# Attention of one layer: query rotation with weighted tables, scores in three rounded products, value products one block per job

## The edit

- The query heads are turned without being normalised: the tables hold cos and sin times the gain (four small products ahead), and the inverse root of a row's mean square, times the scale of the scores, becomes the per-row scale of the exponential and of its bias. Keys are turned as before.
- ScalarE copies a result first and squares it second.
- The transposed heads are stored as high and low halves of type fp32r (copy on ScalarE, subtraction on VectorE), and a score is three products.
- Each of the four blocks of a value product goes into a job of its own. Heads 4 to 7 are transposed at jobs 9, 13, 17 and 21.

```diff
--- before.py
+++ after.py
@@ -214,10 +214,10 @@
             ("gla_mask", [P, P], U32), ("gla_gate_up", [P, S]))
         dch = stat[:, 80:104].rearrange("p (b d c) -> p b d c", b=GLA_H, d=2)
         dlog = stat[:, 104:128].rearrange("p (b d c) -> p b d c", b=GLA_H, d=2)
-        qkv, qn, qr, qT, kT, at_tmp, at_pb, at_pT, at_rstd = overlay(
-            ("at_qkv", [P, TT, 1536]), ("at_qn", [P, TT, 1280]), ("at_qr", [P, TT, 1280]), ("at_qT", [P, AT_H, S]),
-            ("at_kT", [P, AT_KV, S]), ("at_tmp", [P, 1024]),
-            ("at_probs", [P, 4, S]), ("at_probs_T", [P, 2, TT, S]), ("at_rstd", [P, 48]))
+        qkv, qn, qr, kT_hi, kT_lo, at_tmp, at_pb, at_pT, at_rstd, at_gain = overlay(
+            ("at_qkv", [P, TT, 1536]), ("at_qn", [P, TT, 1280]), ("at_qr", [P, TT, 1280]), ("at_kT_hi", [P, AT_KV, S], F32R),
+            ("at_kT_lo", [P, AT_KV, S], F32R), ("at_tmp", [P, 1024]),
+            ("at_probs", [P, 4, S]), ("at_probs_T", [P, 2, TT, S]), ("at_rstd", [P, 112]), ("at_gain_turn", [P, 4, TT * 64]))
 
         sb("normed_place", [P, TT, D])
 
...
@@ -1012,7 +1012,7 @@
 
 
             jobs = H * TT
-            for i in range(jobs + LAG + 1):
+            for i in range(jobs + LAG + KT):
                 between(i)
                 if i < jobs:
                     if i >= SC:
@@ -1026,22 +1026,22 @@
                     for kk in range(KT):
                         mm = nc.tensor.transpose(PS[2 + j % 2][:, kk * P:(kk + 1) * P], pbuf[:, j % SC, kk * P:(kk + 1) * P], ident)
                     mm.then_inc(pt_bank, 1)
-                j = i - LAG - 1
-                if j >= 0 and j % TT == TT - 1:
-                    h = j // TT
-                    pe.wait_ge(pt_sbuf, j + 1)
-                    if h >= 2:
-                        pe.wait_ge(oT_lo, h - 1)
-                    for kk in range(KT):
-                        mm = nc.tensor.matmul(PS[4 + h % 2][:, :], value(kk, h), pTbuf[:, h % 2, kk, :], start=(kk == 0), stop=(kk == KT - 1))
-                    mm.then_inc(pv_bank, 1)
+                h, kk = divmod(i - LAG - TT, KT)
+                if 0 <= h < H:
+                    if kk == 0:
+                        pe.wait_ge(pt_sbuf, TT * (h + 1))
+                        if h >= 2:
+                            pe.wait_ge(oT_lo, h - 1)
+                    mm = nc.tensor.matmul(PS[4 + h % 2][:, :], value(kk, h), pTbuf[:, h % 2, kk, :], start=(kk == 0), stop=(kk == KT - 1))
+                    if kk == KT - 1:
+                        mm.then_inc(pv_bank, 1)
             pe.wait_ge(oT_lo, H)
 
-        def act_attend(a, at, H, KT, scale, pbuf, pTbuf, between):
+        def act_attend(a, at, H, KT, scale_of, pbuf, pTbuf, between):
 
             jobs = H * TT
             n = KT * P
-            for i in range(jobs + LAG + 1):
+            for i in range(jobs + LAG + KT):
                 between(i)
                 j = i - LAG
                 if 0 <= j < jobs:
@@ -1056,31 +1056,30 @@
                     if i >= SC:
                         a.wait_ge(pt_bank, i - SC + 1)
                     nc.scalar.activation(pbuf[:, i % SC, 0:n], PS[SC_BANKS[i % SC]][:, 0:n], ACT.Exp, bias=stat[:, 96 + i:97 + i],
-                                         scale=scale, accum_out=stat[:, 128 + i:129 + i]).then_inc(sc_exp, 1)
-                j = i - LAG - 1
-                if j >= 0 and j % TT == TT - 1:
-                    h = j // TT
+                                         scale=scale_of(i), accum_out=stat[:, 128 + i:129 + i]).then_inc(sc_exp, 1)
+                h, kk = divmod(i - LAG - TT, KT)
+                if 0 <= h < H and kk == KT - 1:
                     a.wait_ge(pv_bank, h + 1)
                     nc.scalar.activation(hT_hi[:, h, :], PS[4 + h % 2][:, :], ACT.Copy).then_inc(oT_hi, 1)
 
-        def dve_attend(v, ch, at, H, KT, scale, pbuf):
+        def dve_attend(v, ch, at, H, KT, minus_scale_of, pbuf, between):
 
             jobs = H * TT
             n = KT * P
-            for i in range(jobs + LAG + 2):
+            for i in range(jobs + LAG + KT + 1):
+                between(i)
                 if i < jobs:
                     v.wait_ge(sc_bank, i + 1)
                     ch.link(nc.vector.reduce_max(stat[:, 64 + i:65 + i], PS[SC_BANKS[i % SC]][:, 0:n], AX_X))
-                    nc.vector.tensor_scalar(stat[:, 96 + i:97 + i], stat[:, 64 + i:65 + i], -scale, None, ALU.mult).then_inc(sc_max, 1)
+                    nc.vector.tensor_scalar(stat[:, 96 + i:97 + i], stat[:, 64 + i:65 + i], minus_scale_of(i), None, ALU.mult).then_inc(sc_max, 1)
                 j = i - 1
                 if 0 <= j < jobs:
                     v.wait_ge(sc_exp, j + 1)
                     ch.link(nc.vector.reciprocal(stat[:, 160 + j:161 + j], stat[:, 128 + j:129 + j]))
                     nc.vector.tensor_scalar(pbuf[:, j % SC, 0:n], pbuf[:, j % SC, 0:n], stat[:, 160 + j:161 + j], None,
                                             ALU.mult).then_inc(sc_norm, 1)
-                j = i - LAG - 2
-                if j >= 0 and j % TT == TT - 1:
-                    h = j // TT
+                h, kk = divmod(i - 1 - LAG - TT, KT)
+                if 0 <= h < H and kk == KT - 1:
                     v.wait_ge(oT_hi, h + 1)
                     nc.vector.tensor_tensor(hT_lo[:, h, :], PS[4 + h % 2][:, :], hT_hi[:, h, :].bitcast(F32), ALU.subtract).then_inc(oT_lo, 1)
 
@@ -1088,7 +1087,10 @@
 
         AT_ORDER = (2, 0, 1)
         LATE = AT_H // 2
-        LATE_AT = 14
+        LATE_AT = {9: 0, 13: 1, 17: 2, 21: 3}
+
+        def late_bank(e):
+            return 5 - e % 2
 
         def at_block(blk):
 
@@ -1120,6 +1122,29 @@
             link(eng.tensor_tensor(tmp, x2, turn("cos"), ALU.mult))
             return eng.tensor_tensor(o2, o2, tmp, ALU.add)
 
+        def at_turn_q(eng, link, blk):
+
+            n, s0, w, heads = at_heads(blk)
+            x, o = heads(qkv), heads(qr)
+            turn = lambda i: at_gain[:, i, :].rearrange("p (t x) -> p t x", t=TT).unsqueeze(2).broadcast_to([P, TT, n, 64])
+            x1, x2, o1, o2 = x[:, :, :, 0:64], x[:, :, :, 64:128], o[:, :, :, 0:64], o[:, :, :, 64:128]
+            tmp = at_tmp[:, 0:TT * n * 64].rearrange("p (t h x) -> p t h x", t=TT, x=64)
+            eng.tensor_tensor(o1, x1, turn(0), ALU.mult)
+            eng.tensor_tensor(o2, x1, turn(1), ALU.mult)
+            link(eng.tensor_tensor(tmp, x2, turn(2), ALU.mult))
+            link(eng.tensor_tensor(o1, o1, tmp, ALU.subtract))
+            link(eng.tensor_tensor(tmp, x2, turn(3), ALU.mult))
+            return eng.tensor_tensor(o2, o2, tmp, ALU.add)
+
+        def at_row_scale(first):
+            return lambda i: at_rstd[:, first + 16 * (i // 16) + 4 * (i % TT) + (i // TT) % 4:][:, 0:1]
+
+        def at_high(j):
+            return hT_hi[:, j, :] if j < AT_H else kT_hi[:, j - AT_H, :]
+
+        def at_low(j):
+            return hT_lo[:, j, :] if j < AT_H else kT_lo[:, j - AT_H, :]
+
         def attn_pe(pe, at):
 
             def turn_heads(js, first, bank):
@@ -1137,26 +1162,34 @@
             pe.wait_ge(at_rope, 2)
             pe.wait_ge(at_sbuf, AT_KV)
             turn_heads(range(LATE), AT_KV, lambda i: i)
-            pe.wait_ge(at_sbuf, AT_KV + LATE)
 
             def score(h, t, bank):
-                return nc.tensor.matmul(bank[:, :], qT[:, h, t * P:(t + 1) * P], kT[:, h // (AT_H // AT_KV), :], start=True, stop=True)
+                g, rows_ = h // (AT_H // AT_KV), slice(t * P, (t + 1) * P)
+                if h == 0 and t < 2:
+                    pe.wait_ge(at_sbuf, AT_KV + t + 1)
+                elif h >= LATE and t == 0:
+                    pe.wait_ge(at_sbuf, AT_KV + h + 1)
+                nc.tensor.matmul(bank[:, :], hT_hi[:, h, rows_], kT_hi[:, g, :], start=True, stop=False)
+                nc.tensor.matmul(bank[:, :], hT_hi[:, h, rows_], kT_lo[:, g, :], start=False, stop=False)
+                return nc.tensor.matmul(bank[:, :], hT_lo[:, h, rows_], kT_hi[:, g, :], start=False, stop=True)
 
             def value(kk, h):
                 g = h // (AT_H // AT_KV)
                 return qkv[:, kk, (NQK + g) * P:(NQK + g + 1) * P]
 
             def late_heads(i):
-                e = i - LATE_AT
-                if 0 <= e < AT_H - LATE:
+                if i == LAG:
+                    pe.wait_ge(at_sbuf, AT_KV + LATE)
+                if i in LATE_AT:
+                    e = LATE_AT[i]
+                    pe.wait_ge(at_sbuf, AT_KV + LATE + e)
                     if e == 0:
                         pe.wait_ge(at_rope, 3)
-                        pe.wait_ge(oT_lo, 2)
                     else:
-                        pe.wait_ge(at_sbuf, AT_KV + LATE + e)
-                    turn_heads([LATE + e], 0, lambda i: 5)
-                elif e == AT_H - LATE:
-                    pe.wait_ge(at_sbuf, NQK)
+                        pe.wait_ge(oT_lo, e)
+                    turn_heads([LATE + e], 0, lambda i: late_bank(e))
+                elif i - 2 in LATE_AT:
```

(110 more changed lines are left out.)

## What the kernel has to compute

```python
def attn_mixer(h, w_qkv, q_norm, k_norm, w_out, cos, sin):
    proj = h @ w_qkv                                  # [512, 1536]
    q, k, v = jnp.split(proj, [1024, 1280], axis=-1)  # 8 heads, 2 heads, 2 heads of 128
    ...
    q = apply_rope(rmsnorm(q, q_norm), cos, sin)      # mean square over the 128 of a head
    k = apply_rope(rmsnorm(k, k_norm), cos, sin)
    ...
    s = jnp.einsum('bkgqd,bksd->bkgqs', q_blk, k) * 128 ** -0.5
    p = jax.nn.softmax(s, axis=-1)
    o = jnp.einsum('bkgqs,bksd->bkgqd', p, v)
    ...
    return o @ w_out

def apply_rope(x, cos, sin):
    x1, x2 = x[..., :half], x[..., half:]
    return jnp.concatenate([x1 * cos - x2 * sin, x1 * sin + x2 * cos], axis=-1)
```

## Baseline

| | |
|---|---|
| time, median of three runs | 1723.03 us (1719.92, 1723.03, 1895.83) |
| the profiled execution: time; span of its slowest core | 1718.28 us; 1716.5 us |
| busy share of the span, PE / DVE / ACT / POOL | 90% / 48% / 25% / 61% |
| chain that ended last: PE / DVE / DMA | 71% / 12% / 8% |
| third projection pass, first product | 707.44 us |
| first score product of the attention | 738.85 us |
| output projection behind the attention, first product | 825.16 us |
| granted clock 710 to 739, 739 to 760, 760 to 824 us | 0.90, 0.81, 1.00 |
| busy 739 to 824 us (85 us): PE, DVE, ACT, POOL | 77.42, 58.04, 48.85, 26.50 us |

### One profiled run, no edit

How to read it: one execution, slowest core, us unless ns; L and a number is a source line. 1 busy time by engine, 2 the same in 40 slices (tenths; PEclk the granted TensorE clock), 3 DMA queues, 4 the chain that set the end, 5 groups by cost and what they waited for, 6 DMA issues and landing times.

```text
span 1716.5 us, 16919 instructions; the slowest of 8 cores (1706.5 to 1716.5 us)
## 1 busy us (share of the span) xinstructions
PE 1547.4 (90%) x6676; PEld 1134.2 (66%) x6676; DVE 822.4 (48%) x1133; ACT 425.2 (25%) x752; POOL 1054.9 (61%) x545
## 2 busy tenths in 40 slices
PE   6989899999999999979999999999999999936555
PEld 5767777888888887835778888888767865401001
DVE  1089533665156603986146631664143431385543
ACT  3234532221022203246132210221132521110000
POOL 5767225888788875860458887888726410177661
PEclk9999899999999999989999999999999898755556
DMA  5222102222222222200134222222233368599997
GB/s 171 87 74 86 37 27 74 98 93 95 96 99 98 99 98 74 86 25 1 53 108 160 98 99 97 90 96 98 86 109 104 101 217 295 166 320 327 331 329 240
DMA packets 60287, 216.29 MB, mean 126 GB/s; under 512 B 7120, under 2 KB 8016, under 8 KB 59952
## 3 DMA queue, kind: packets, MB, share of 16 engines
q1 hardware_dynamic: 38880, 141.58, 24.7%
q0 software_dynamic: 18432, 67.12, 11.9%
q10 hardware_dynamic: 2896, 6.52, 1.3%
HBM read 214.79 MB, written 0.26 MB: 125 GB/s over the span
## 4 chain that ended last, share of the span: by engine, by line
PE 71%; DVE 12%; DMA 8%; ACT 3%; issue 3%; POOL 2%; POOLq 0%; DVEq 0%; ACTq 0%
PE bank L384 34%; PE bank L425 23%; DMA XN<-in_peer_u,ro_experts 3%; DMA w_hi_spent<-in_peer_v,ro_experts 2%; DMA hT_lo_spent<-in_peer_u,ro_experts 2%; PE bank L1296 2%; PE bank L1036 2%; DVE gla_b L870 1%; PE bank L1143 1%; DVE gla_la L874 1%; DVE hT_lo L493 1%; DVE gla_la L868 1%; DVE XN L528 1%; DVE at_probs L1079 1%; PE bank L475 1%
## 5 line engine op out<-in xcount | busy, mean ns | idle before, releaser
L2101 POOL TENSOR_TENSOR w_hi<-w_raw,zero 128x1024 fp32r<-128x1024 f32 x202 | 389.5, 1928 | 443.4 <-PE bank L425 265.4
L2103 POOL TENSOR_TENSOR w_lo<-w_raw,w_hi 128x1024 fp32r<-128x1024 f32 x202 | 509.2, 2521 | 15.9
L384 PE MATMUL bank<-hT_hi,w_hi 128*128 128x512 f32 x848 | 331.5, 391 | 2.3 <-DVE hT_lo L493 2.3
L384 PE MATMUL bank<-hT_lo,w_hi 128*128 128x512 f32 x848 | 330.4, 390 | 0.0
L384 PE MATMUL bank<-hT_hi,w_lo 128*128 128x512 f32 x848 | 330.4, 390 | 0.0
L384 PEld LDWEIGHTS bank<-hT_hi,w_hi 128*128 128x128 f32 x848 | 159.6, 188 | 37.7 <-issue 4.0
L384 PEld LDWEIGHTS bank<-hT_hi,w_lo 128*128 128x128 f32 x848 | 159.5, 188 | 33.4
L384 PEld LDWEIGHTS bank<-hT_lo,w_hi 128*128 128x128 f32 x848 | 159.5, 188 | 33.1 <-issue 0.2
L425 PE MATMUL bank<-w_hi,hT_hi 128*128 128x512 f32 x416 | 165.2, 397 | 10.2 <-ACT gla_v L782 5.8
L425 PE MATMUL bank<-w_lo,hT_hi 128*128 128x512 f32 x416 | 163.4, 393 | 0.0
L425 PE MATMUL bank<-w_hi,hT_lo 128*128 128x512 f32 x416 | 163.3, 393 | 0.0
(11 more groups left out here) (413 smaller groups left out, 2063.4 us busy)
## 6 DMA issues: line engine op xcount, KB each, us to landing
w_raw<-in_weights SPq DMA_DIRECT2D x202, 512.0 KB, 3.5
tail_ring<-in_tail_weights SPq DMA_DIRECT2D x27, 512.0 KB, 8.1
hT_hi_spent<-in_tail_weights SPq DMA_DIRECT2D x10, 512.0 KB, 13.1
hT_lo_spent<-in_tail_weights SPq DMA_DIRECT2D x10, 512.0 KB, 13.7
w_raw<-in_tail_weights SPq DMA_DIRECT2D x9, 512.0 KB, 8.9
w_hi_spent<-in_tail_weights SPq DMA_DIRECT2D x7, 512.0 KB, 13.1
w_lo_spent<-in_tail_weights SPq DMA_DIRECT2D x5, 512.0 KB, 13.3
X<-in_x ACTq DMA_DIRECT2D x4, 512.0 KB, 9.5
```

Of the source, the lines that this page charges most:

```text
L384: mm = nc.tensor.matmul(bank[:, 0:n], w[:, s, k * P:(k + 1) * P], h[:, k, 0:n], start=(k == 0 and i == 0), stop=(k == KD - 1 and i == 2))
L2101: nc.gpsimd.tensor_tensor(w_hi[:, s, :], w_raw[:, s, :], zeros, ALU.add).then_inc(w_hi_done, 1)
L2103: nc.gpsimd.tensor_tensor(w_lo[:, s, :], w_raw[:, s, :], w_hi[:, s, :].bitcast(F32), ALU.subtract).then_inc(w_split, 1)
```

## On the chip

The kernel now needs 0.77% less time.

| | before | after |
|---|---|---|
| time, median | 1721.21 us | 1706.81 us |
| ratio, 95% interval | | 0.9923 [0.9902, 0.9943] |
| span of the profiled execution, slowest core | 1716.5 us | 1707.3 us |

The ratio is 13 us of 1721 (10 to 17); it leaves out executions in which the cores of one die were some per cent slower, as happens now and then with either kernel.

What follows compares the result with a forecast made beforehand. The third projection pass was taken to bound the chip until 729 us, TensorE to set the pace from about 783. Gains of 7.4 + 2 + 3.5 + 2.5 = about 15 us take 1721.5 to 1707 us, range 1699 to 1715.

Steps and rivals of the forecast that it cites:

- The failed step: Ahead of the attention: query turn hidden under the third projection pass, first maximum at about 735 instead of 742.67, some 8 us.
- The score term: Attention from about 783 us: three rounded products cost 0.68 us instead of 0.86, over some 20 jobs 3.5 us.
- The term for spreading: First heads of the attention: spread value products smooth VectorE and ScalarE waits, 2 to 3 us, taking no work away.
- The GpSimd term: Early attention: GpSimd's turn ends about 14 us earlier, slow scaling stretch shrinks by about 5 us, worth perhaps 2 us.
- The rival: Attention at full clock, both other engines following, all its waits gone: saves 35 us, 1686 us; faster by over 2%, chance 0.03.

## Afterwards

### Why the prediction was right in the total and wrong in its terms

The forecast was 1707 us (1699 to 1715), and 1706.81 us came. It expected a gain of 15 us, 7.4 of them ahead of the attention, and 13 were measured, none of them there on five of the eight cores. Two errors of opposite sign lie under the total; that they cancel is luck.

**Main cause.** Per job of the attention (one row tile of one head), VectorE first takes the maximum of the scores. From the first of these maxima to the output projection the changed kernel takes 72.7 to 73.2 us instead of 84.2, and that is where the gain lies. The largest part of it comes from spreading the value products, one block to a job. With the four blocks of a head back in one place the stretch took 81.5 to 82.0 us, with each score back as one plain product 76.6 to 77.1, with GpSimd's turn of heads 4 to 7 ten us later and two products longer 75.3, and with all three back 84.0, at 0.9992 of the time of the kernel before. One at a time the three cost 8.8, 3.9 and 2.1 to 2.6 us, more than the 11 us of all together, because they share a pace. With the plain score and the four blocks in one place it took 83.1 to 83.5. So, step by step from 84.0, the earlier and shorter GpSimd turn gives 0.5 to 0.9 us, spreading 6.5 and the three-product score 3.9; with the last two in the other order the score gives 1.6 and spreading 8.8.

**The failed step: some 8 us at the start.** The prediction said that the first maximum would come at about 735 instead of 742.67 us, because the query turn no longer waits for roots and scaling. The turn did leave the path: it ended at 718.31 us on the slowest core, under the pass. But measured from the first projection product the first maximum came at 77.8 us on three cores and 80.0 on five, where it was 78.9. One reading and two costs were missed.

First, 742.67 was the second job's maximum. The first stood at 740.96 in the time order of VectorE in the kernel before, so the forecast was worth 6 us, not 8, from the start:

```profile
740.96 0.69 DVE L1073 TENSOR_REDUCE stat<-bank 128x1 f32<-128x512 f32 x1 [1.77 <-PE bank L1143]
```

Second, the key sums started 0.5 us later behind the first projection product, as forecast with 0.6; but the multiplication behind them, on 8 elements a row, then fell on a running GpSimd operation and took 2.33 us instead of 0.36. The key turn ended 2.0 us later behind the first projection product, TensorE idled for 2.7 us instead of 0.7 ahead of the key transposes, and its granted clock fell to 0.50. The third pass took 23.4 to 23.7 us instead of 22.0.

Third, from the end of that pass to the first maximum it took 9.0 us on five cores and 6.8 on three, because more such multiplications lay in one line with the low halves. One took 1.23 us on every core; another took 2.4 us on the five cores and 0.17 on the three.

With these small multiplications gone, their factors given to ScalarE's root, the first maximum came 72.2 us behind the first projection product, 6.7 us sooner than before and close to the forecast (735 is 73.0 behind it). Against that kernel the changed one lost 2.0 us ahead of the third pass, 1.4 to 1.6 in it and 2.0 or 4.3 behind it, together 5.6 to 7.8. So the step's mechanism was right, and this is what hid it. A length in it was off without harm: the query turn was to take 16.9 us and took 9.3, five of its six products 1.2 us each while GpSimd did nothing from 711.17 to 717.31 us; with the small multiplications gone, and GpSimd at work beside it, it took 16.3.

**The under-sized terms.** The score term was 0.18 us by 20 jobs, 3.5 us; plain scores alone cost 3.9 us. That holds, but only because the value blocks are spread. The term for spreading was 2.5 us, said to smooth waits in the first heads and to take no work away; no row was given for its size, and it was worth 6.5 to 8.8. The reason given was half the matter. With the four blocks in one lump of 3.44 us no score is made, VectorE stands still for 2.75 us, and afterwards VectorE's chain of maximum, scaling and subtraction sets the pace: 8.9 to 9.8 us a head, where TensorE's work after the cheaper scores is 8.0. So a lump that cost little when TensorE had 8.64 us of work a head (it was busy for 38.23 of 39.60 us) would have eaten more than half of the score's gain (1.6 us left of 3.9). The GpSimd term was 2 us, for some 5 us less of GpSimd's work beside VectorE behind the first maximum. That time shrank by 12.4 to 14.7 us (from 20.8 to 8.4 or 6.1). Putting 9 to 11 us of it back cost 2.1 to 2.6 us alone and 0.5 to 0.9 us beside the other two: the amount was too small and the worth of a microsecond too high.

**The rival** was an attention at full clock and without any wait, for 35 us. TensorE is busy without a gap from 762 to 801 us, but the start stayed: for some 11 us VectorE takes up to 2.5 us a job, most of it beside GpSimd, and from 743 to 754 us the granted clock was 0.69.

**What is left open.** Of 13 us of time 10.3 to 12.1 are seen in the two stretches. The rest is within the interval of the ratio and was not looked for. The spaced transposes of heads 4 to 7, the low halves and the scale per row of the exponential were never undone alone; they are in every experiment. With the value blocks in one lump, the heads during which late heads are transposed took 0.9 us more than those after them.

### What to carry to other kernels

When a pipeline's main engine does a lump of work that its helpers cannot use, the helpers stand still for its length and can be the bottleneck after it; here making the scores cheaper was worth 1.6 us beside the lump of 3.44 us and 3.9 us once it was cut up and spread over the jobs. Price two such changes together, not each from the kernel before. And ahead of a critical handoff look for tiny VectorE operations beside a busy GpSimd: one and the same multiplication of 32 elements a row cost 0.17 us on three cores and 2.4 us on five, by when it started. The trace of the kernel before had a warning: a multiplication of 16 elements a row that took 1.87 us.

### What the runs showed of the hardware

**A multiplication of 8 elements a row ended only with GpSimd's operation beside it.** In time order, the kernel before, VectorE and then GpSimd (start us, us, engine, line, operation):

```profile
685.80 0.36 DVE L1217 TENSOR_SCALAR stat<-stat 128x8 f32<-128x8 f32 x1
...
708.91 1.87 DVE L1217 TENSOR_SCALAR stat<-stat 128x16 f32<-128x16 f32 x1
```

```profile
684.24 1.89 POOL L2101 TENSOR_TENSOR w_hi<-w_raw,zero 128x1024 fp32r<-128x1024 f32 x1 [1.08 <-PE bank L425]
...
708.36 2.39 POOL L2103 TENSOR_TENSOR w_lo<-w_raw,w_hi 128x1024 fp32r<-128x1024 f32 x1
```

The changed kernel, VectorE and then GpSimd:

```profile
686.72 2.33 DVE L1250 TENSOR_SCALAR stat<-stat 128x8 f32<-128x8 f32 x1
689.33 0.20 DVE L1263 RECIPROCAL at_rstd<-stat 128x8 f32<-128x8 f32 x1 [0.28 <-ACT stat L1215]
```

```profile
686.64 2.38 POOL L2164 TENSOR_TENSOR w_lo<-w_raw,w_hi 128x1024 fp32r<-128x1024 f32 x1
```

Before, the operation ended at 686.16, with the GpSimd operation that ended at 686.13, and the one on 16 elements ended at 710.78, with GpSimd's at 710.75. After, it started 0.08 us behind a GpSimd operation and ended with it: 689.05 and 689.02. So it was on every core: 0.36 us before, 2.33 to 2.34 after. A reciprocal and a maximum that start beside a GpSimd operation are not held: at 744.36 us in the changed kernel a reciprocal took 0.16 us, and a maximum at 742.49 took 0.68. The Trainium skill, SBUF — State Buffer, section "SBUF: two separate sides", describes a port pair shared by the two engines as an exclusive lock kept for the whole instruction, the loser blocking fully. The trace agrees: the ends lie within 0.03 us of each other. The probabilities' scaling took 1.55 us beside GpSimd and 0.49 alone.

**After 2.7 us without work TensorE's clock fell, after 0.7 us it did not.** Windows of the changed kernel, and then of the kernel without the small multiplications, which idled for less (columns: window, length, busy us of PE, PEld, DVE, ACT, POOL, granted clock, DMA). Behind the idle time both ran the same eight transposes:

```profile
707.00:709.00 2.00, 0.00 (x1) 0.01 (x1) 1.97 (x2) 0.40 (x1) 1.92 (x2) 1.00 0.77 244
709.00:711.00 2.00, 2.00 (x11) 1.81 (x12) 2.00 (x1) 1.16 (x2) 2.00 (x1) 0.71 0.08 27
711.00:713.00 2.00, 2.00 (x6) 1.52 (x5) 2.00 (x2) 0.00 (x0) 0.17 (x1) 0.50 0.21 45
713.00:715.00 2.00, 2.00 (x10) 1.66 (x9) 1.97 (x3) 0.00 (x0) 0.00 (x0) 0.94 0.58 217
```

```profile
702.00:705.80 3.80, 3.07 (x15) 2.22 (x13) 3.67 (x4) 2.98 (x7) 3.05 (x2) 1.00 0.16 24
705.80:708.00 2.20, 2.20 (x14) 1.99 (x15) 2.20 (x1) 1.44 (x3) 2.12 (x2) 1.00 0.57 218
```

A granted clock of 0.50 is 1.2 GHz, 1.00 is 2.4 GHz. TensorE idled from 706.28 to 709.00 us, and from 709.8 to 713.2 us it worked at the lower level; the pass grew from 22.0 to 23.6 us on this core. After the 0.7 us idle of the other kernel the clock stayed at 1.00 and the pass took 22.0.

**A scale per row is not free on either engine.** ScalarE's exponential on 512 elements a row took 686 ns with a constant scale (the kernel before) and 779 ns with one from a tile (the changed kernel); VectorE's one-element multiplication took 154 and 214 ns. Neither was on the path in the steady part.
